# A new order for the last output products of the first attention and the norm behind them

## What was changed

In the loop's last turn with products, TensorE takes units 1 and 2 of the second half for tile 0, where it took unit 1 for both tiles. Behind the loop it takes the last two units of tile 0, then units 1, 3 (of the first half) and 2 of tile 1, then the turns of tile 0, and then tile 1's last unit. ScalarE and VectorE prepare the second half's unit 2 inside the loop, and the items of both engines behind the loop are put into another order.

```diff
-            outs = [linear("nsa_out1", 2, (o_hi, o_lo), o_two("nsa"), True, [exped.at(("nsa", 7, 1, 1))])]
+            def out_products(half, j, t):
+                free = [exped.at(("nsa", 7, 1, 1))] if half else [z_done.at(("nsa_z1", 1)), m_reduced.at(("nsa", 23))]
+                tile_products(f"nsa_out{half}", j, t, 1 + half, (o_hi, o_lo), lambda k, _: o_two("nsa")(k), *free)
...
-                if i in (9, 10):
-                    next(outs[0])
+                for j, t in {9: ((0, 0), (0, 1)), 10: ((1, 0), (2, 0))}.get(i, ()):
+                    out_products(1, j, t)
...
-            for t in range(TT):
-                for half, j in ((0, 3), (1, 2), (1, 3)):
-                    tile_products(f"nsa_out{half}", j, t, 1 + half, (o_hi, o_lo), lambda k, _: o_two("nsa")(k))
+            for half, j, t in ((0, 3, 0), (1, 3, 0), (1, 1, 1), (0, 3, 1), (1, 2, 1)):
+                out_products(half, j, t)
...
             tile_turns(0, [ada_cols.at(9), o_evicted.at(("nsa", 7))])
+            out_products(1, 3, 1)
@@ scalar, in nsa_hook @@
+                if step == 1 and i == 8:
+                    rounds(of["nsa_out1"][2], 0)
@@ scalar, behind the loop @@
             rounds(of["nsa_out1"][3], 0)
-            rounds(q0[0], 0)
             square_half(1, 0, 0, free_squares, x_added.at(("nsa", 0, 0)))
             square_half(1, 0, 1, x_added.at(("nsa", 1, 0)))
+            rounds(q0[0], 0)
+            tile_scales(0)
+            square_half(1, 1, 0, x_added.at(("nsa", 0, 1)))
+            tile_round(0, 0)
             rounds(q0[1], 0)
-            tile_scales(0)
-            tile_round(0, 0)
-            square_half(1, 1, 0, x_added.at(("nsa", 0, 1)))
+            tile_round(0, 1)
+            tile_round(0, 2)
             rounds(q0[2], 0)
-            tile_round(0, 1)
             square_half(1, 1, 1, x_added.at(("nsa", 1, 1)))
+            tile_round(0, 3)
             rounds(q0[3], 0)
-            tile_round(0, 2)
             tile_scales(1)
-            tile_round(0, 3)
@@ vector, in nsa_hook @@
+                if step_ == 1 and i == 9:
+                    rests(of["nsa_out1"][2], 0)
@@ vector, behind the loop @@
-            rests(q0[0], 0)
+            rests(of["nsa_out1"][3], 0)
             half_gated(0, 0)
             half_added(0, 0)
             half_gated(1, 0)
...
             half_gated(0, 1)
             tile_mean(0)
             half_added(0, 1)
+            rests(q0[0], 0)
+            tile_modulate(0, 0)
+            tile_modulate(0, 1)
+            tile_rest(0, 0)
             rests(q0[1], 0)
-            tile_modulate(0, 0)
+            tile_rest(0, 1)
+            tile_modulate(0, 2)
             half_gated(1, 1)
-            tile_rest(0, 0)
+            tile_modulate(0, 3)
+            tile_rest(0, 2)
             half_added(1, 1)
-            tile_modulate(0, 1)
-            tile_modulate(0, 2)
-            tile_rest(0, 1)
             rests(q0[2], 0)
+            tile_rest(0, 3)
             tile_mean(1)
-            tile_rest(0, 2)
-            tile_modulate(0, 3)
             rests(q0[3], 0)
-            tile_rest(0, 3)
```

## The computation

```python
# nsa_mixer ends:     return (o * jax.nn.silu(z)) @ w_out
# first_block:
for i in range(DEPTH):
    shift, scale, gate = jnp.split(cond @ ada_w[i] + ada_b[i], 3, axis=-1)
    h = rms_norm(x, norm_g[i]) * (1 + scale[:, None, :]) + shift[:, None, :]
    ...
    x = x + gate[:, None, :] * y
# moba_mixer begins:  q, k, v, z = split_cols(h @ w_in, [Q_W, KV_W, KV_W, Q_W])
```

## The kernel as it stood

| | |
|---|---|
| median of 3 runs | 895.42 us |
| profiled execution, its time | 894.6 us |
| its span in the profile | 892.6 us |
| TensorE matmul busy | 867.4 us (97%) |
| VectorE busy | 611.5 us (69%) |
| ScalarE busy | 495.1 us (55%) |
| granted clock of TensorE | 1.0 throughout |
| chain that ended last | TensorE 87%, VectorE 5%, ScalarE 4% |
| one gate product (L2168), one add to x (L2174) | 0.69 us each |
| two modulations (L2190), one unit's remainder (L1663) | 0.73 us, 1.2 us |

### One profiled run, no edit

How to read it: one execution, slowest core, us unless ns; L and a number is a source line. 1 busy time by engine, 2 the same in 40 slices (tenths; PEclk the granted TensorE clock), 3 DMA queues, 4 the chain that set the end, 5 groups by cost and what they waited for, 6 DMA issues and landing times.

```text
span 892.6 us, 14774 instructions
## 1 busy us (share of the span) xinstructions
PE 867.4 (97%) x5801; PEld 789.1 (88%) x5801; DVE 611.5 (69%) x974; ACT 495.1 (55%) x782; POOL 174.0 (19%) x189
## 2 busy tenths in 40 slices
PE   3999999999999999999999999999999999999998
PEld 3789898998688989999998888799998999999886
DVE  5884788978868787666665556596668666666552
ACT  3634767564747656544444447687765644444431
POOL 1026355563054710000000004280000000000000
PEclk9999999999999999999999999999999999999999
DMA  9956655456472565666667555553345566665650
GB/s 362 364 204 212 213 189 190 124 177 208 138 258 88 189 209 160 198 189 189 189 189 216 160 155 186 165 165 95 115 124 175 178 194 188 186 188 186 205 176 24
DMA packets 45844, 163.38 MB, mean 183 GB/s; under 512 B 5200, under 2 KB 5584, under 8 KB 45776
## 3 DMA queue, kind: packets, MB, share of 16 engines
q1 hardware_dynamic: 45776, 162.44, 57.3%
HBM read 161.37 MB, written 1.05 MB: 182 GB/s over the span
## 4 chain that ended last, share of the span: by engine, by line
PE 87%; DVE 5%; ACT 4%; issue 2%; DMA 1%; SPq 0%; POOL 0%; DVEq 0%; ACTq 0%
PE bank L518 36%; PE bank L506 33%; PE bank L533 3%; PE bank L865 2%; PE bank L703 2%; PE bank L680 2%; DVE ada_acc L1748 1%; DMA x<-in_x 1%; PE bank L705 1%; PE bank L656 1%; PE bank L613 1%; PE bank L684 1%; ACT w_hi L1104 1%; DVE w_lo L1663 1%; PE bank L707 1%
## 5 line engine op out<-in xcount | busy, mean ns | idle before, releaser
L1104 ACT ACTIVATE w_hi<-w_raw 128x1024 fp32r<-128x1024 f32 (+2 forms) x249 | 259.5, 1049 | 224.7 <-PE bank L518 121.3
L1663 DVE TENSOR_TENSOR w_lo<-w_raw,w_hi 128x1024 fp32r<-128x1024 f32 (+2 forms) x249 | 301.4, 1221 | 76.4 <-ACT w_hi L1104 75.7
L518 PE MATMUL bank<-h_hi,w_hi 128*128 128x256 f32 x904 | 254.4, 281 | 0.2 <-ACT tok_k L1108 0.2
L518 PE MATMUL bank<-h_lo,w_hi 128*128 128x256 f32 x904 | 251.6, 278 | 0.0
L518 PE MATMUL bank<-h_hi,w_lo 128*128 128x256 f32 x904 | 251.5, 278 | 0.0
L518 PEld LDWEIGHTS bank<-h_lo,w_hi 128*128 128x128 f32 x904 | 171.3, 189 | 0.5 <-issue 0.2
L518 PEld LDWEIGHTS bank<-h_hi,w_hi 128*128 128x128 f32 x904 | 169.8, 188 | 1.3 <-issue 0.9
L518 PEld LDWEIGHTS bank<-h_hi,w_lo 128*128 128x128 f32 x904 | 169.7, 188 | 0.0
L506 PE MATMUL bank<-w_hi,h_hi 128*128 128x512 f32 (+1 forms) x240 | 95.7, 399 | 0.8 <-issue 0.5
L2533 POOL TENSOR_TENSOR ada_acc<-ada_acc,w_raw 128x512 f32<-128x512 f32 x56 | 82.3, 1471 | 68.4 <-ACT w_raw L1108 63.3
L506 PE MATMUL bank<-w_lo,h_hi 128*128 128x512 f32 (+1 forms) x240 | 93.1, 388 | 0.0
(11 more groups left out here) (321 smaller groups left out, 1402.8 us busy)
## 6 DMA issues: line engine op xcount, KB each, us to landing
w_raw<-in_weights SPq DMA_DIRECT2D x298, 512.0 KB, 4.3
w_raw<-in_weights SPq DMA_DIRECT2D x4, 360.0 KB, 3.5
x<-in_x SPq DMA_DIRECT2D x1, 1024.0 KB, 9.2
gate_row<-in_gate_bias SPq DMA_DIRECT2D x2, 512.0 KB, 7.0
out<-x SPq DMA_DIRECT2D x4, 256.0 KB, 3.2
w_raw<-in_weights SPq DMA_DIRECT2D x3, 256.0 KB, 2.7
const<-in_constants SPq DMA_DIRECT2D x1, 285.5 KB, 5.2
cols<-in_columns SPq DMA_DIRECT2D x1, 208.5 KB, 2.3
```

The costliest lines, as they stand in the source:

```text
L518: mm = e.matmul(o, ws[p], xs[q], start=(k + kk == 0 and i == 0 and b % 2 == 0), stop=(k + kk == kts - 1 and i == 2 and (b % 2 == 1 or b == ...
L1104: e.activation(w_hi[i % NSPLIT][:, 0:c], raw[v % NRAW][:, 0:c], ACT.Copy).then_inc(*rounded(v))
L1663: e.tensor_tensor(w_lo[i % NSPLIT][:, 0:c], raw[v % NRAW][:, 0:c], w_hi[i % NSPLIT][:, 0:c].bitcast(F32), ALU.subtract).then_inc(*rested(v))
```

## Expected

TensorE was taken to bound the stretch, with VectorE's order deciding and VectorE the chain from the first tile's turns on. The second turns' delay was added to the time before: 895.4 + 4.9 = 900.3 us, range 897.8 to 901.8.

## Measured

Change in run time: +0.56%.

The changed kernel took 900.84 us (median of 4 runs, 899.5 to 901.17), against 895.67 us for the kernel before on the same chip (the three runs of the table above and one more): 5.2 us more, ratio 1.0056 with a 95% interval of 1.0044 to 1.0068. The predicted 900.3 us was 0.5 us low.

What follows compares the result with a forecast made beforehand.

Steps and rivals of the forecast that it cites:

- More work between the two means: Behind the first turns VectorE is the chain; query splits stand between other work, second mean at 239.4 us.
- The wait for the second output half's unit 2: Loop's last turn: TensorE wants unit 2 at 218.6 us, VectorE has it ready at 220.1, a wait of 1.5 us.
- The first mean behind a gate product: First tile's norm: mean at 227.7 us instead of 226.6, turns at 229.8 instead of 228.6, TensorE idle 1.3 us before them.
- The wait ahead of query unit 2: Behind the first turns: VectorE splits query unit 2 at 238.9 us, and TensorE waits about 3.4 us for it.
- the place of the second turns: Second tile's turns start at 241.1 us instead of 236.18, 4.9 us later.
- what follows the second turns: Rest of the kernel: the same TensorE-bound work, so nearly all of the 4.9 us delay stays.
- The rival: VectorE splits in gaps, the last unit fills idle TensorE before the first products, returning 1.8 us: 893.6 us; faster 0.06.

Runs made afterwards that it cites:

- the two short remainders: Changed kernel, but VectorE makes only the first 128 of 1024 columns of the remainders of query units 1 and 2; 898.32 us, ratio 1.0038.
- TensorE's order alone: Changed kernel with ScalarE's and VectorE's orders put back as before, so only TensorE takes its new order; 903.98 us, ratio 1.0104.

## Review

### Why the prediction was right, and where its sizes were off

The main cause of the 5.2 us is that VectorE, which works in the order written, has more to do ahead of what TensorE waits for. Between the means of the two tiles this costs 3.1 us, and the new orders of ScalarE and VectorE do it without TensorE's. Ahead of the first tile's mean it costs 1.2 us, as TensorE's new order asks for an output unit before VectorE has its remainder. A further 0.9 us in the profiled run comes behind the second mean, with TensorE's clock, which fell after an idle stretch of 2.66 us. Places are counted from a common zero point, TensorE's last turns (transposes) inside the attention loop; the first mean and turns are those of tile 0's norm, the second those of tile 1's.

**More work between the two means.** The prediction said that VectorE would be the chain behind the first turns, as the remainders of query units 0 to 2 now stand among gate products, adds and modulations. That was so. Between the two means VectorE takes, besides what stood there before, one weight unit's remainder (1.22 us), two modulations (0.72 us together) and two remainders of normed rows (0.42 us each): 2.8 us of work moved in. These two windows, each from the first to the second mean, show it, before and after (columns: window, length, busy us of PE, PEld, DVE, ACT and POOL, clock, DMA share, GB/s):

```profile
226.60:234.28 7.68, 6.10 (x28) 3.96 (x26) 6.91 (x15) 6.15 (x12) 0.94 (x1) 1.00 0.27 84
```

```profile
229.06:239.84 10.78, 6.57 (x31) 4.54 (x30) 9.46 (x21) 6.40 (x13) 1.00 (x1) 1.00 0.33 97
```

VectorE is busy 9.46 us instead of 6.91, and the stretch is 3.10 us longer. The rest is idle time: 1.32 us instead of 0.77, of which VectorE waits 0.47 us for ScalarE's rounding of query unit 1. By the prediction the second mean was 239.4 - 234.28 = 5.1 us late; measured, it is 26.81 - 22.50 = 4.3 us late, 1.2 of them from the first mean. With only ScalarE's and VectorE's orders changed and TensorE's left alone, the kernel took 898.8 us against 895.2 before, and the second mean was 3.1 us late: this part comes from those two orders alone; what ScalarE's order does without VectorE's was not tried. With the remainders of query units 1 and 2 cut to an eighth, which takes 1.9 us out of VectorE's queue, the changed kernel fell to 898.3 us; the second mean came 0.85 us earlier, and then waited for ScalarE's rounding instead. With the second tile's last output unit put back ahead of the first tile's turns it took 900.0 us, and the second mean did not move (0.02 us): TensorE's order at that point only decides where its idle time stands.

The Trainium skill, "TensorE: Matmul & The Clock Gate", Part 1, "Architectural detail: the array is 16× 32×32, not 1× 128×128", says under engine queue depths that the ScalarE and VectorE queues are strictly first in, first out. The traces here agree: VectorE's rows come in the order written, and with the first mean put ahead of a gate product it came 0.91 us earlier, and the second mean, far behind it in the queue, 0.96 us earlier.

**The wait for the second output half's unit 2.** Predicted 1.5 us, measured 1.22. The prediction had TensorE ask for it six products into the loop's last turn with output products, when VectorE has just come free and takes another unit's remainder first. With unit 1 taken for both tiles in the loop, as before the change, the wait was gone, the first mean came 1.19 us earlier, and the kernel took 899.4 us.

**The first mean behind a gate product.** The prediction had the first mean behind a gate product of tile 1, 1.1 us late, with 1.3 us of idle TensorE ahead of the turns; measured 1.2 us late and 1.32 us idle. The mean stood behind this gate product before the change too, and as many output products of TensorE lead up to it from the loop's last turn on; what moved it is the wait of 1.22 us above. With the mean put ahead of that gate product it came 0.91 us earlier, and the second mean 0.96 us earlier. So this is the same loss passed on, and the two are not to be added: either repair alone gave back 0.9 to 1.2 us, and the first tile was 1.2 us late in all.

**The wait ahead of query unit 2.** Predicted 3.4 us, measured 2.66. The sum did not use it; it went by the place of the second turns: predicted 4.9 us late, measured 28.79 - 24.40 = 4.4 us. Part of the 4.4 us is the clock, which the prediction did not have: in the two profiled runs with changed VectorE order where it stayed at 1.0, the second turns start 1.6 us behind the second mean, here 1.98 us. That leaves about 4.0 us (an estimate from these rows) for what the 4.9 stood for.

**The term that was left out: the clock.** The sum took what follows the second turns, and the turns, as equal. In the profiled run the granted clock had a mean of 0.58 from 239.60 to 243.40 us, after TensorE's idle 2.66 us; the turns took 1.57 us instead of 0.79. From the second mean to query unit 3's products, which follow the second turns, it is 2.69 us before and 3.55 us after, but 2.62 us both with only ScalarE's and VectorE's orders changed and with the two short remainders, the two profiled runs whose clock stayed at 1.0. So the fall cost 0.9 us in the profiled run, and 1.21 + 3.10 + 0.86 = 5.17 us is the whole difference. Of the four runs of the changed kernel three had a mean granted clock of 0.998 over the span and took 900.7 to 901.2 us; the one at 1.0 took 899.5 us, 3.8 us above the kernel before. That the predicted number came this close is in part luck: the second mean was taken 0.8 us too late, and that stood for a clock term that was missing.

**The rival.** The prediction's strongest way to the other side had VectorE take its remainders in gaps, so that the 1.8 us that TensorE idles before the change came back. VectorE had too few gaps between the means: it was idle for only 1.3 us there (10.78 - 9.46), while 2.8 us of work had been moved in. It also needed TensorE to be kept busy by the last unit ahead of the query's products; that unit filled 1.5 us there, and the wait for query unit 2 behind it was 2.66 us.

### What to carry to other kernels

Where two engines hand work to each other in written order, place the first thing that the next long stage waits for (here the norm's mean), count the work that each queue has in front of it, and compare that count before and after: 2.8 us moved in front of the second mean became 3.1 us. Filling idle time of the engine that bounds the kernel with an item from elsewhere gains nothing when the queue that feeds it is what it waits for. An order that helps one engine has to be tried together with the orders of the others: TensorE's order alone cost 8.8 us, the orders of ScalarE and VectorE alone 3.7 us, all together 5.2 us.

### What was not expected of the hardware

**Behind one idle stretch of 2.7 us the clock could fall, and did not always.** The same wait of 2.65 to 2.66 us stands in the profiled runs with only ScalarE's and VectorE's orders changed (granted clock 1.0 over the span) and of the changed kernel with tile 1's last unit ahead of the turns (0.998). In the latter the products behind it follow each other every 0.43 us instead of 0.23:

```profile
238.53 0.77 PE L869 MATMUL bank<-w_hi,h_hi 128*128 128x512 f32 x1 [2.65 <-DVE w_lo L1669]
...
239.10 0.63 PE L869 MATMUL bank<-w_lo,h_hi 128*128 128x512 f32 x1
239.52 0.63 PE L869 MATMUL bank<-w_hi,h_lo 128*128 128x512 f32 x1
239.95 0.63 PE L869 MATMUL bank<-w_hi,h_hi 128*128 128x512 f32 x1
```

and in the former they keep their pace:

```profile
238.06 0.40 PE L865 MATMUL bank<-w_lo,h_hi 128*128 128x512 f32 x1
238.29 0.40 PE L865 MATMUL bank<-w_hi,h_lo 128*128 128x512 f32 x1
238.53 0.39 PE L865 MATMUL bank<-w_hi,h_hi 128*128 128x512 f32 x1
```

The clock went to its lower level of 1.2 GHz from 2.4 GHz. The Trainium skill, "TensorE: Matmul & The Clock Gate", Part 1, "Wait — 56ns, not 53.3ns?", gives 426.7 ns from start to start for 512 columns at the lower one; the 0.43 us here agree. Of the five profiled runs with this wait the clock fell in four. With the wait cut to 1.36 us by the two short remainders it stayed at 1.0 in 5 of 6 runs. What decided whether it fell in a given run stays open.

**The same instructions did not always take the same time to the zero point.** It came at 211.8 to 213.0 us in seven of the eight profiled runs, and at 215.3 us in that with TensorE's order alone, though all have the same work up to there. The spans of two profiles (892.6 and 899.2 us) therefore differ by 6.6 us where the medians differ by 5.2; distances from a common instruction do not have this fault.
